# Roots by Sqrt and reciprocal, a chunk left out, and the convolution tails turned over earlier

**Profiler page.** How to read it: one execution, slowest core, us unless ns; L and a number is a source line. 1 busy time by engine, 2 the same in 40 slices (tenths; PEclk the granted TensorE clock), 3 DMA queues, 4 the chain that set the end, 5 groups by cost and what they waited for, 6 DMA issues and landing times. The chain is left out here.

```text
span 4287.3 us, 40072 instructions
## 1 busy us (share of the span) xinstructions
PE 2409.7 (56%) x12930; PEld 1503.6 (35%) x12930; DVE 2519.9 (59%) x6417; ACT 794.3 (19%) x2064; POOL 2505.5 (58%) x2180
## 2 busy tenths in 40 slices
PE   7666791165465884674657882266475882013345
PEld 5556570053242451453443550153242550000011
DVE  3254349885676227968766267885665248864400
ACT  2232213211212103212222113111212103000000
POOL 0000003886677566776666458886676666777776
PEclk9768795587687897886788996586686995555577
DMA  3100125799889999987888898899899998999999
GB/s 141 37 4 15 68 67 177 240 364 353 301 322 377 347 409 361 349 309 261 288 307 307 338 390 317 296 369 348 314 331 341 396 409 285 364 370 409 409 409 383
DMA packets 357187, 1273.71 MB, mean 297 GB/s; under 512 B 45466, under 2 KB 52698, under 8 KB 352244
## 3 DMA queue, kind: packets, MB, share of 16 engines
q0 software_dynamic: 313344, 1140.99, 71.0%
q1 hardware_dynamic: 41332, 114.96, 7.2%
q10 hardware_dynamic: 2304, 15.21, 0.9%
HBM read 1265.84 MB, written 4.31 MB: 296 GB/s over the span
## 5 line engine op out<-in xcount | busy, mean ns | idle before, releaser
L2426 POOL DMA_INDIRECT slots<-in_peer_expert_u,table x1088 | 1386.8, 1275 | 1237.2 <-DVE table L1916 692.6
L1933 DVE SCALAR_TENSOR_TENSOR slots<-slots,xe 128x1024 f32<-128x1024 f32 x1088 | 1294.7, 1222 | 473.6 <-DMA slots<-in_peer_expert_u,table 395.4
L2426 POOL DMA_INDIRECT slots<-in_peer_expert_v,table x1088 | 1118.5, 1028 | 530.1 <-issue 296.0
L1174 PE MATMUL ps<-slots,band 128*32 128x512 f32 x4352 | 731.6, 804 | 758.9 <-DMA slots<-in_peer_expert_v,table 694.5
L1174 PEld LDWEIGHTS ps<-slots,band 128*32 128x32 f32 x4352 | 159.3, 132 | 1178.4 <-issue 1139.7
L704 PE MATMUL ps<-region_h,region_w 128*128 128x288 f32 (+1 forms) x1024 | 276.5, 428 | 105.2 <-ACTq L2059 64.3
L704 PEld LDWEIGHTS ps<-region_h,region_w 128*128 128x128 f32 x1024 | 207.7, 208 | 173.3 <-issue 113.5
L1142 PE MATMUL ps<-region_h,region_w 128*128 128x288 f32 (+1 forms) x1024 | 253.5, 401 | 0.1
L723 PE MATMUL ps<-arena,region_h 128*128 128x256 f32 (+5 forms) x1120 | 228.9, 360 | 19.4 <-DMA arena<-in_w_in 14.0
L1142 PEld LDWEIGHTS ps<-region_h,region_w 128*128 128x128 f32 x1024 | 190.9, 191 | 80.0 <-issue 44.3
L723 PEld LDWEIGHTS ps<-arena,region_h 128*128 128x128 f32 (+1 forms) x1120 | 181.5, 184 | 74.5 <-issue 27.5
(11 more groups left out here) (367 smaller groups left out, 3478.3 us busy)
## 6 DMA issues: line engine op xcount, KB each, us to landing
region_w<-in_w_in SPq DMA_DIRECT2D x64, 512.0 KB, 6.6
region_w<-in_peer_w_query SPq DMA_DIRECT2D x64, 512.0 KB, 6.7
slots<-in_peer_expert_u,table POOLq DMA_INDIRECT x1088, 6.3
slots<-in_peer_expert_v,table POOLq DMA_INDIRECT x1088, 6.7
arena<-in_w_in ACTq DMA_DIRECT2D x12, 1024.0 KB, 9.3
arena<-in_w_out SPq DMA_DIRECT2D x12, 1024.0 KB, 10.2
arena<-in_w_in SPq DMA_DIRECT2D x8, 1024.0 KB, 14.3
region_h<-in_w_out SPq DMA_DIRECT2D x4, 1024.0 KB, 8.7
```

Of the source, the lines that this page charges most:

```text
L1174: mm = nc.tensor.matmul(ps[32 * j:32 * j + 32, 6 + half_, :], window(m % BAND, row), ring[places.slot((1, m))][:, half_ * 512:(half_ + 1) ...
L1933: V.scalar_tensor_tensor(rows, rows, 1.0, xe[:, u, :], ALU.mult, ALU.mult, accum_out=own).then_inc(x_.u_free, 1)
L2426: G.indirect_dma_start(ring[slot], None, rows, bass.IndirectOffsetOnAxis(ap=numbers, axis=0)).then_inc(loaded[slot], 16)
```

**Starting point.**

| what | before |
|---|---|
| time, median of 3 runs (range) | 4272.76 us (4269.8 to 4288.04) |
| span of the profiled execution, its own time | 4287.3 us |
| busy: PE, DVE, ACT, POOL | 2409.7, 2519.9, 794.3, 2505.5 us |
| gathers: u rows and v rows | 1088 and 1088, 1140.99 MB |
| ACT table loads ahead of the Ln and the Exp of `inv_root` (L2009, L2011) | 27 and 28, 1283 ns each |
| DVE waiting for the turned tails (L1274) | 118.0 us in 4 waits, the longest 86.2 us |

**Computes.**

```python
D_MODEL, SEQ, DEPTH, DEC_SEQ, CHUNK, EPS = 1024, 512, 2, 32, 64, 1e-6

def rms_norm(x, g):
    y = x * lax.rsqrt(jnp.mean(x * x, axis=-1, keepdims=True) + EPS)
    return y * g

def causal_conv(x, buf, w):                    # also returns the last three rows before the convolution
    xp = jnp.concatenate([buf, x], axis=1)
    y = sum(xp[:, j:j + L] * w[j] for j in range(4))
    return y, xp[:, -3:]

def gated_delta_chunked(q, k, v, g, beta, s0): # 4 heads, 128 x 128; L is padded to whole chunks
    ...
    def step(S, inp):
        v_new = u_i - w_i @ S
        o = (q_i * exp(g_i)) @ S + (q_i @ k_i.T * dec_i) @ v_new
        S = S * exp(g_last) + (k_i * exp(g_last - g_i)).T @ v_new

def hgrn2_chunked(q, k, v, log_f, s0):         # 4 heads, 64 x 64
    def step(S, inp):
        o = attn @ v_i + (q_i * exp(b)) @ S
        S = exp(b_last) * S + (k_i * exp(b_last - b)).T @ v_i

def peer(x, w_query, sub_keys, expert_u, expert_v):
    ...                                        # top 16 of 128 x 128 experts for each of 8 heads
    act = gelu(einsum('td,ted->te', xb, expert_u[eidx]))
    return einsum('te,ted->td', gate * act, expert_v[eidx])

def trunk_layer(x, ...):
    a_qkv, a_z, ... = split(rms_norm(x, norm_mix) @ w_in)
    conv, new_conv = causal_conv(a_qkv, conv_buf, conv_w)
    o_a = rms_norm(gated_delta_chunked(...)) * silu(a_z)
    o_b = rms_norm(hgrn2_chunked(...)) * silu(b_g)
    o_c = chunk_causal_attention(...)          # its latents are normalised by rms_norm, too
    x = x + concat([o_a, o_b, o_c]) @ w_out
    x = x + peer(rms_norm(x, norm_ffn), ...)
```

**Patch.**

`inv_root` becomes `root`: ScalarE takes Sqrt alone, and VectorE takes the reciprocal before it uses the result, in both layer norms, in the output norms of both recurrences and in the latents' norm. The sample tile's second chunk, which holds no token, is left out of both recurrences, and the gated delta rule's output steps of that tile touch 64 rows. TensorE turns the tails after column 13 of the projection, in banks that the next matmuls use, VectorE copies them at planned time 80, and TensorE waits for that copy before it goes on to the token-major part. Semaphores that TensorE raised after it had waited for its own matmuls are gone, and the loads wait for the matmuls' semaphore itself. Cut to its core:

```diff
 ORDER = [(2, 0, 1), (0, 1)]
 WIDTH = [2 * P + DEC, 2 * P]
 STAGES = [(l, g) for l in range(DEPTH) for g in range(2)]
+CHUNKS = [[(k, c) for k, t in enumerate(ORDER[g]) for c in range(1 if HALVES[g][t] == 4 else 2)] for g in range(2)]
+LAST_OF_STREAM = [0, 3]
 MT = 3
 MP = MT * P
 
...
                 sp.dma_start(params, i.params[l:l + 1, :].to_broadcast([P, 776])).then_inc(q.params_ready, 16)
             e.until(20)
             for j in range(3, 16):
-                sp.wait_ge(q.wcol_used, j - 2)
+                sp.wait_ge(q.col_bank, j - 2)
                 load_column(sp, q.wcol_ready[j % 3], i.w_in, l, j)
             sp.wait_ge(q.tail_ready, 1)
             dst, rows = ((o.s_conv, slice(3, 6)), (o.p_conv, slice(0, 3)))[g]
...
             pe.wait_ge(q.h_copy_v, n)
             pe.wait_ge(q.h_copy_a, n)
             pe.wait_ge(early_w, 6 * 16 * (s + 1))
+            def turn_tails():
+                pe.wait_ge(q.tails_in, NJ)
+                if g == 0:
+                    pe.wait_ge(q.wh_ready, 1)
+                for j in range(NJ):
+                    mm = nc.tensor.transpose(ps[0:6, 2 + j // 4, j % 4 * P:j % 4 * P + P], tails[:, j, :], ident)
+                mm.then_inc(q.tail_bank, 1)
             for j in range(16):
                 if j >= 3:
                     pe.wait_ge(q.wcol_ready[j % 3], 16 * (j // 3))
                     mm = nc.tensor.matmul(ps[:, j % 2, 0:W], w[:, c, :], hT[:, c, :], start=(c == 0), stop=(c == KC - 1))
                 mm.then_inc(q.col_bank, 1)
                 e.until(24 + 4 * j)
-                pe.wait_ge(q.col_bank, j + 1)
-                pe.sem_inc(q.wcol_used, 1)
-            if g == 0:
-                pe.wait_ge(q.wh_ready, 1)
+                if j == 13:
+                    turn_tails()
+            pe.wait_ge(q.tail_ready, 1)
             for k, (_, m, _, _) in enumerate(TM_CHUNKS + [(W_BA, 8, 0, False)]):
                 if k < len(TM_CHUNKS):
                     if k >= 2:
                         mm = nc.tensor.matmul(ps[0:R, 2 + b % 4, 0:m], hT[:, c, u * P:u * P + R], w[:, c, :], start=(c == 0), stop=(c == KC - 1))
                     mm.then_inc(q.tm_bank, 1)
                     e.until(90 + 6 * k + 2 * u)
-                pe.wait_ge(q.tm_bank, (k + 1) * n)
-                pe.sem_inc(q.tm_used, 1)
-
-            pe.wait_ge(q.col_read, 16)
-            pe.wait_ge(q.tails_in, NJ)
-            pe.wait_ge(q.tm_read, 7 * n)
-            for j in range(NJ):
-                mm = nc.tensor.transpose(ps[0:6, j // 4, j % 4 * P:j % 4 * P + P], tails[:, j, :], ident)
-            mm.then_inc(q.tail_bank, 1)
+        def chunks_of(g, k):
+            return [c for k_, c in CHUNKS[g] if k_ == k]
+        def out_rows(g, k):
+            return slice(0, C * len(chunks_of(g, k)))
+        def chunks_to(g, k):
+            return sum(k_ <= k for k_, _ in CHUNKS[g])
 
         def hgrn_tensor(pe, g, e):
             q = hgrn
...
                 for h in range(4):
                     nc.tensor.matmul(ps[:, 1 + k % 2, h * C:(h + 1) * C], hattn[:, u, h, :], tm[:, u, T_V + h * C:T_V + (h + 1) * C],
                                      start=(h == 0), stop=True, skip_group_check=True)
-                for c in range(2):
-
-                    pe.wait_ge(q.s_ready, 2 * k + c + 1)
+                for c in chunks_of(g, k):
+                    pe.wait_ge(q.s_ready, CHUNKS[g].index((k, c)) + 1)
                     for r in range(2):
                         mm = nc.tensor.matmul(ps[half(c), 1 + k % 2, r * P:(r + 1) * P], qe[:, r, u * P + c * C:u * P + c * C + C],
                                               hs[:, r, :], start=False, stop=True, skip_group_check=True)
...
                 e.until(now + 8)
                 if more:
                     turn_gram(2)
-                open_chunk(k, 1)
+                if (k, 1) in CHUNKS[g]:
+                    open_chunk(k, 1)
                 if more:
                     turn_a(2)
-                close_chunk(k, 1)
+                if (k, 1) in CHUNKS[g]:
+                    close_chunk(k, 1)
                 e.until(now + 13)
                 if more:
                     turn_kv(2)
...
                 mm.then_inc(q.q_bank, 1)
                 if j >= 1:
                     scores(j - 1)
-                pe.wait_ge(q.q_bank, j + 1)
-                pe.sem_inc(q.wcol_used, 1)
                 e.until(now + 22 + 5 * j)
             scores(15)
 
...
 
         V = nc.vector
 
-        def norm_vector(v, q, g, e, gained, now):
+        def norm_vector(v, q, g, e, gained, now, done):
             n, hT = len(HALVES[g]), hT_of(g)
             v.wait_ge(q.rs_ready, 1)
+            V.reciprocal(rs[:, 0:n], rs[:, 0:n]).then_inc(q.v_done, done.up())
+            v.wait_ge(q.v_done, done.n)
             v.wait_ge(*gained)
             for u, t in enumerate(HALVES[g]):
                 V.scalar_tensor_tensor(xb[:, u, :], x[:, t, :], rs[:, u:u + 1], gain, ALU.mult, ALU.mult).then_inc(q.xb_ready, 1)
...
                         ins.then_inc(q.v_done, done.up())
                 ins.then_inc(q.y_ready, 1)
                 e.until(30 + 4 * j)
+            e.until(80)
+            v.wait_ge(q.tail_bank, 1)
+            V.tensor_copy(region_v[0:6, 0:QKV], ps[0:6, 2:5, :].rearrange("p b n -> p (b n)")).then_inc(q.tail_ready, 1)
             e.until(88)
             for k in range(12):
                 v.wait_ge(q.tm_read, min(7 * n, n * k // 2 + 1))
                 e.until(90 + 3 * k)
-            v.wait_ge(q.tail_bank, 1)
-            V.tensor_copy(region_v[0:6, 0:QKV], ps[0:6, 0:3, :].rearrange("p b n -> p (b n)")).then_inc(q.tail_ready, 1)
 
         def hgrn_vector(v, l, g, e):
             q, done = hgrn, Count()
...
             for k, u in enumerate(ORDER[g]):
                 v.wait_ge(q.kd_bank, k + 1)
                 V.tensor_copy(kdt[:, k % 2, :], ps[:, 0, 0:256]).then_inc(q.kd_ready, 1)
-                for c in range(2):
-                    m = 2 * k + c
+                for c in chunks_of(g, k):
+                    m = CHUNKS[g].index((k, c))
                     e.until(now + 60 + 12 * k + 6 * c)
                     v.wait_ge(q.ds_bank, m + 1)
                     V.tensor_tensor(hds.rearrange("p (r e) -> p r e", r=2), ps[:, 3 + c, 0:256].rearrange("p (r e) -> p r e", r=2),
...
                             V.memset(hs, 0.0).then_inc(q.s_ready, 1)
                     else:
                         ins.then_inc(q.s_ready, 1)
-                    if m + 1 < 2 * n:
+                    if m + 1 < len(CHUNKS[g]):
                         v.wait_ge(q.s_ready, m + 2)
 
                 v.wait_ge(q.osq, k + 1)
                 V.tensor_reduce(ss[:, 0:4], hosq.rearrange("p (h n) -> p h n", h=4), AX.X, ALU.add).then_inc(q.oss, 1)
                 e.until(now + 68 + 12 * k)
                 v.wait_ge(q.ors, k + 1)
+                V.reciprocal(sr[:, 0:4], sr[:, 0:4]).then_inc(q.v_done, done.up())
+                v.wait_ge(q.v_done, done.n)
                 V.tensor_tensor(hosq.rearrange("p (h n) -> p h n", h=4), ps[:, 1 + k % 2, 0:256].rearrange("p (h n) -> p h n", h=4),
                                 heads(sr[:, 0:4], C), ALU.mult).then_inc(q.o_scaled, 1)
                 v.wait_ge(q.o_scaled, k + 1)
...
                     hh = slice(h * P, (h + 1) * P)
                     ins = V.scalar_tensor_tensor(S[:, hh], S[:, hh], egl[:, c * gate_n + t * GH + h:c * gate_n + t * GH + h + 1],
                                                  ps[:, 5, hh], ALU.mult, ALU.add)
-                if m == (1, 3)[g]:
+                if m == LAST_OF_STREAM[g]:
                     ins.then_inc(q.v_done, done.up())
                     v.wait_ge(q.v_done, done.n)
                     V.tensor_copy(gs_out, S).then_inc(q.s_saved, 1)
...
 
             def output(k, step):
 
-                t = ORDER[g][k]
+                t, R = ORDER[g][k], out_rows(g, k)
                 if step == 0:
                     v.wait_ge(q.osq, k + 1)
-                    V.tensor_reduce(ss[:, 0:4], h3(OSQ), AX.X, ALU.add).then_inc(q.oss, 1)
+                    V.tensor_reduce(ss[R, 0:4], h3(OSQ[R, :]), AX.X, ALU.add).then_inc(q.oss, 1)
                 elif step == 1:
                     v.wait_ge(q.ors, k + 1)
-                    V.tensor_tensor(h3(OSQ), h3(ps[:, 4, :]), heads(sr[:, 0:4]), ALU.mult).then_inc(q.o_scaled, 1)
+                    V.reciprocal(sr[R, 0:4], sr[R, 0:4]).then_inc(q.v_done, done.up())
+                    v.wait_ge(q.v_done, done.n)
+                    V.tensor_tensor(h3(OSQ[R, :]), h3(ps[R, 4, :]), heads(sr[R, 0:4]), ALU.mult).then_inc(q.o_scaled, 1)
                 else:
                     v.wait_ge(q.o_scaled, k + 1)
-                    V.tensor_tensor(tm[:, t, 0:512], OSQ, tm[:, t, 0:512], ALU.mult).then_inc(q.o_done, 1)
+                    V.tensor_tensor(tm[R, t, 0:512], OSQ[R, :], tm[R, t, 0:512], ALU.mult).then_inc(q.o_done, 1)
 
             now += 20
             gate_rows(0)
...
                 more = k == 1 and n == 3
```

(62 more changed lines are left out.)

**Predicted.** The mixers' chain of dependent steps was taken to bound the first stage, and to share engines with gathers later. About 33 us there plus 48 later, together about 81, turned 4272.76 into 4192 us, range 4140 to 4240.

**After the run.** Change in run time: -1.5%.

| | before | changed |
|---|---|---|
| time, median of 4 runs (range) | 4271.44 us (4269.8 to 4288.04) | 4208.91 us (4203.97 to 4218.28) |
| ratio, 95% interval | | 0.9846 (0.9817 to 0.9876) |
| span of the profiled execution | 4287.3 us | 4205.6 us |
| ACT table loads in the whole trace | 117 | 80 |
| busy: PE, DVE, ACT | 2409.7, 2519.9, 794.3 us | 2389.2, 2519.2, 739.7 us |

The kernel is faster by 62.5 us, by the interval 53 to 78. The profiled execution of before is the longest of its four (4288.04 us), so that the two spans lie 82 us apart; differences of single phases beside gathers carry some of that scatter.

The account below looks back on a forecast made before the run.

Parts of the forecast that it names:

- the side that was called the likeliest: Whole kernel: faster, given a chance of 0.86, against 0.09 for the same and 0.05 for slower.
- the 60% share: Three later stages, beside gathers: 60% of about 80 us saved on their chains, 48 us, shortens the kernel.
- The 80: Three later stages: about 80 us comes off their chains of dependent steps, before the part lost beside gathers.
- 7 us of tails: Projection's end, each stage: the tails' copy and store hide under token-major matmuls, transposes stay on TensorE; 7 us a stage.
- 4 of waits: TensorE, each stage: dropping its waits saves an estimated 4 us a stage.
- 28 of norms: Norms: Sqrt and reciprocal for Ln and Exp save about 1.25 us each, 40 us in all, 12 in the first stage.
- 9.5 of a chunk: Both recurrences, two stages: dropping a second chunk saves 3.5 us in HGRN2 and 6 in the delta rule, 9.5 a stage.
- gathers near their limit: Later stages: gathers' DMA share is 0.93 where VectorE is mostly idle, 0.84 where busy, so only part of the saving counts.
- First stage, 33 us predicted: First stage, nothing beside the mixers: 7 + 12 + 9.5 + 4, about 33 us gained.
- The way to the other side: Mid-phase copy behind expert dots delays TensorE; three stages lose 20 us each, overlapped savings vanish: about 4300 us; slower 0.05.

**Why the prediction held, and which step of it missed.**

**The main cause.** The changed kernel took 4208.91 us against 4271.44, 62.5 us less. 39.3 us of that were lost by the first of its four stages, which runs before any gather and was 691.9 us long, then 652.6; the four parts of the change, each made alone, took 38.4 us off it, so there the shortenings of the chain of dependent steps add up whole. The other 23 us (14 to 39 by the interval of the times) are what the three later stages kept, with the expert work (gathered rows, dot products, weighted sums) beside them. Most of it came from the hand-over at the projection's end, where all engines waited for the tails to be turned, copied and stored: with the tails' turn-over alone moved to mid-phase the kernel took 0.64% less, about 27 us, of which 6.7 us fell in the first stage.

**The time.** 4192 us was predicted, with 4140 to 4240 as the range; 4208.91 lies inside, and the ratio, 0.9846 with an interval up to 0.9876, is clear of 1: faster by 1.5%, the side that was called the likeliest. It came out 17 us long.

**The step that missed: the 60% share.** The prediction counted about 80 us off the chains of the three later stages and let 60% of it, 48 us, reach the end. The mis-sized term is the share. With all expert work taken out of both kernels, those three stages fell by 26.0 + 36.6 + 26.9 = 89.5 us; beside the gathers about 23 us were kept (62.5 less 39.3), a quarter, and at the upper end of the interval (39 us) still less than half. The 80 itself does not follow from the prediction's own terms: 7 us of tails and 4 of waits in each of three stages, 28 of norms and 9.5 of a chunk make 70.5. That 80 came near 89.5 is luck, since the terms for one stretch were too small: from the end of routing to the first work of HGRN2, which is the projection, the later stages fell by 19.3, 18.3 and 18.5 us without expert work, where 7 + 4 and one norm make about 12. The reason given for the share, gathers near their limit, was not tested by itself. In the third stage's HGRN2 phase VectorE was busy for 110 of 126 us before and after, about 62 of them at dot products, and the saved 5.6 us for the Exp came back as 3.0 us more behind TensorE, which was waiting for gathered rows, and 3.1 us more for gathered rows themselves. That phase fell from 88.1 to 80.9 us without expert work and not at all with it (126.4 and 126.8 us). Whether VectorE's dots, GpSimd's issue or the DMA's bandwidth holds the later stages as a whole was not separated.

**First stage, 33 us predicted, 39.3 measured.** Each part made alone shows which term was off. Tails: 7 predicted, 6.7 measured. Norms: 12 predicted, 14.0 measured. The sample tile's second chunk: 9.5 predicted, 9.8 measured, but that is in part luck: 5.5 us fell in HGRN2, 2.4 in the delta rule and 2.1 in routing, which has no chunks, not 3.5 and 6. With either of these two parts alone the first HGRN2 phase ran at a granted TensorE clock of 0.56, in the kernel before at 0.50. About 2 us of the norms' 14.0 (in HGRN2) and 4 of the chunk's 9.8 (in HGRN2 and routing) go with TensorE's clock, as an estimate from its busy times; why the clock differed stays open. TensorE's dropped waits: 4 predicted as an estimate, 7.9 measured; each column group of the projection had waited 0.30 us for TensorE's own matmuls, and with these waits alone taken out the token-major part took 64.8 us in place of 67.8.

**The norms.** The mechanism was right: VectorE's 1.88 us of waiting for the Exp became 0.37 us for a Sqrt whose table was already there, and 0.18 us for the reciprocal. That it would pay for norms beside gathers, too, was too much: with the new roots alone the kernel took 0.25% less, 11 us (4 to 17), while its first stage lost 14.0 us. Beside gathers nothing was kept that the runs can show. The Trainium skill's page "ScalarE: Activation LUTs", section "Table sets: the hidden batching unit", says that Ln followed by Exp needs one load, since one set holds both; this case's trace disagrees: the Ln and the Exp of these 28 roots had 27 and 28 loads of their own. The Trainium skill's page "ScalarE: Activation LUTs", section "What ACT_TABLE_LOAD costs", gives a load 1283 ns and a drain of some 1380 ns on top; the trace agrees with the first, but in the first HGRN2 phase an Exp began at 264.69 us, 0.01 us after its load (from 263.40, 1.28 us long), so no drain is seen here. As an estimate, by the 2.66 us that the Trainium skill's page "ScalarE: Activation LUTs", section "What ACT_TABLE_LOAD costs", gives a switch the norms would have been worth about twice as much, and the measured wait, 1.88 us in all, decides against it.

**The way to the other side.** The fear was that VectorE's copy in mid-phase, standing behind dots, would hold up TensorE by 20 us a stage. TensorE waited for that copy twice, 6.0 us in all. The order of work made the wait real, but two more column groups stand between the transposes and the wait: in the second stage they ran for 7.26 us and left 3.02 us of it to see. Ahead of the transposes TensorE waited another 19.4 us in three waits for the small copies with which VectorE fills the tails. Yet the column part hardly grew: from its first to its last matmul it took 379.4, 330.1 and 421.9 us in the three later stages, against 379.4, 326.2 and 419.7 before.

**What to carry to other kernels.**

Split the span into stretches with and without work beside the critical chain, and price a shortened chain at its full worth only in the first kind; in the second, here, a quarter of it reached the end. Where two programs are woven into one fixed order, look for moments at which all engines stand still together (a store that a meeting waits for): taking such a moment away paid beside gathers (about 20 us), while VectorE's shorter wait for its roots paid nothing there; TensorE's dropped waits lie between (17 us in all, 7.9 of them in the first stage, with an interval of 10 to 24). Read the granted clock of a phase before a few us in it are put down to a part. Making each part alone, and once taking the work beside it away, tells "the saving was not there" from "it was given back".

**What the runs showed of the hardware that was not expected.**

- Ln and Exp in turn loaded a table for nearly every call (55 loads of 1283 ns for 28 roots). Square and Sqrt in turn did not: the Sqrt line had 18 loads for 40 instructions, and the whole trace 80 in place of 117.
- A TensorE wait for the group of matmuls that it had just issued left 0.30 us idle ahead of the next group of 4.12 us, about 7% of that stretch; with the loads waiting on the matmuls' semaphore instead the stretch ran without a gap.
